# Gate products by seven block products on power-of-two scaled inputs, memory keys ahead of the gates

## What was changed

Ga and gb of a pair of output tiles are formed as a 2 x 2 block product in seven products instead of eight (units gm): rows of the weights and columns of the output are halved, positions are halved (TH = 576), and each product is 8 x 2 matmuls of 288 columns. The inputs' sums x1 to x5 take X scaled by a power of two: xp2 multiplies the 16 rows of X by the exponent part of rbc, the mantissa part stays for the multiplication after the product. The weights' sums gwp, gw1, gw3, gw4 are made per slab in a third buffer, so the gate stage has two buffers left for slabs. The key units K leave the gate stage: four go behind cx4 and cx6, twelve stand between the last conv unit U and the first gate product. The first loads of the attention's keys begin in the mix stage instead of in the gate stage. Cut to its core (the first lines are those of the units' orders on TensorE, ScalarE and VectorE, the later ones those of the engines' programs):

```diff
+K_AFTER = {"cx4": 0, "cx6": 1}
...
+        if n in K_AFTER:
+            o += [("K", 2 * K_AFTER[n]), ("K", 2 * K_AFTER[n] + 1)]
+    o += [("K", n) for n in range(2 * len(K_AFTER), 16)]
     for jj in range(8):
         j = 2 * jj
-        o += [("GA", j), ("GA", j + 1), ("GB", j), ("GB", j + 1), ("K", j), ("K", j + 1)]
+        o += [("gm", h, jj, i) for h in range(2) for i in PRODS]
...
+        o += [("ge2", 0, jj), ("sg", j, 0), ("ge2", 1, jj), ("sg", j + 1, 0), ("sg", j, 1), ("sg", j + 1, 1)]
...
+            if c == 5:
+                o += [("rp", 0), ("rp", 1)]
+        if n in K_AFTER:
+            o += [(m, 2 * K_AFTER[n] + d) for d in range(2) for m in ("Kb", "Ko")]
+    todo = [("xp2", k) for k in range(KC)]
+    todo += [(n, c) for c in range(8) for n in ("x1", "x5", "x2", "x3", "x4")]
+
+    first = 2 * len(K_AFTER)
+    step = -(-len(todo) // (16 - first - 1))
+    for n in range(first, 16):
+        if n > first:
+            o += [("Kb", n - 1), ("Ko", n - 1)]
+        o += todo[step * (n - first):step * (n - first + 1)]
+    o += [("Kb", 15), ("Ko", 15)] + [(n, 0, 0) for n in ("gwp", "gw1", "gw3", "gw4")] + [("rp", 2)]
     for jj in range(8):
         j = 2 * jj
-        o += [("g", j, 0), ("g", j + 1, 0), ("g", j, 1), ("g", j + 1, 1)]
-        o += [("Kb", j), ("Ko", j), ("Kb", j + 1), ("Ko", j + 1)]
-        o += [("ma", j), ("mc", j), ("mm", j), ("ma", j + 1), ("mc", j + 1), ("mm", j + 1)]
+        o += [(n, 0, jj) for n in ("ge5", "gt1", "gt4", "g21")]
+        o += [("gwp", 1, jj), ("gw1", 1, jj)]
+        o += [(n, 0, jj) for n in ("gt3", "g12", "gt7", "n11")] + [("gw3", 1, jj), ("gw4", 1, jj)]
+        o += [(n, 0, jj) for n in ("gt6", "n22")]
+        o += [(n, 1, jj) for n in ("ge5", "gt1", "gt4", "g21", "gt3", "g12", "gt7", "n11", "gt6", "n22")]
+        o += [("ma", j), ("mc", j), ("mm", j), ("ma", j + 1)]
+        if jj < 7:
+            o += [(n, 0, jj + 1) for n in ("gwp", "gw1", "gw3", "gw4")]
+        o += [("mc", j + 1), ("mm", j + 1)]
...
+        if first_gate <= i < first_mix:
+            slab_slot.append((first_gate + (i - first_gate) % 2) % NB)
...
+        def gbank(h, i):
+
+            b = {2: 0, 4: 0, 6: 0, 5: 2, 3: 2, 1: 4, 7: 4}[i]
+            b = b if h == 0 or b == 2 else 4 - b
+            return PS[:, b:b + 2, 0:TQ]
...
+                need = PE[kv_units[i - NKV]] if i >= NKV else PE["mix", i // 3]
...
+                elif kind == "gm":
+                    h, jj, i = u[1], u[2], u[3]
+                    raw = slab(("G", h, jj), 32)
+                    ws = wbuf[:, gsum_slot, :].rearrange("p (k n) -> p k n", k=32)
+                    out, first = gbank(h, i), i in (2, 5, 1, 6)
+                    prev = (1, jj - 1) if h == 0 else (0, jj)
+                    if i == 2:
+                        e.wait_ge(dve_op, DVE["gw1", h, jj])
+                        wt, rhs = ws[:, 8:16, :], [X[:, c, 0:TH] for c in range(8)]
+                        if h:
+                            e.wait_ge(dve_op, DVE["gt7", 0, jj])
+                        elif jj:
+                            e.wait_ge(dve_op, DVE["ma", 2 * jj - 1])
+                        else:
+                            e.wait_ge(dve_op, DVE["ya", 7])
+                            e.wait_ge(dve_op, DVE["xp2", 7])
+                    elif i == 5:
+                        wt, rhs = ws[:, 0:8, :], [X[:, 8 + c, TH:TO] for c in range(8)]
+                        if h:
+                            e.wait_ge(dve_op, DVE["g12", 0, jj])
+                        elif jj:
+                            e.wait_ge(dve_op, DVE["mc", 2 * jj - 1])
...
+                    for c in range(8):
+                        for hf in range(2):
+                            mm = e.matmul(out[:, hf, :], lhsT=wt[:, c, :], rhs=rhs[c][:, hf * TQ:(hf + 1) * TQ],
+                                          start=(first and c == 0), stop=(c == 7), skip_group_check=True)
+                    mm.then_inc(pe_unit, 1)
...
+                elif kind == "ge2":
+                    h, jj = u[1], u[2]
+                    if h:
+                        e.wait_ge(dve_op, DVE["gt4", 0, jj])
+                    elif jj:
+                        e.wait_ge(dve_op, DVE["gt4", 1, jj - 1])
+                    e.wait_ge(pe_unit, PE["gm", h, jj, 2])
+                    e.copy(out=q2(ge), in_=gbank(h, 2)).then_inc(act_op, 1)
...
+                    if n % 2 == 0 and n <= 2 * len(K_AFTER):
+                        c, v = {0: (2, 3), 1: (4, 5)}.get(n // 2, (7, 7))
+                        e.wait_ge(dve_op, DVE["z2", c])
+                        e.wait_ge(act_op, ACT["Vb", v, 1])
...
+                    if u[1] == 0:
+                        e.wait_ge(chunkv_out, 16)
+                        e.tensor_scalar(out=rp32.bitcast(I32), in0=rbc[:, 0:TO].bitcast(I32), scalar1=0x7F800000,
+                                        scalar2=None, op0=ALU.bitwise_and).then_inc(dve_op, 1)
...
+                    e.tensor_tensor(out=X[:, k, 0:TO], in0=X[:, k, 0:TO], in1=rpb, op=ALU.mult).then_inc(dve_op, 1)
+                elif kind in ("x1", "x2", "x3", "x4", "x5"):
+                    c = u[1]
+                    lo, hi = X[:, c, 0:TO], X[:, 8 + c, 0:TO]
+                    if kind == "x1":
+                        e.wait_ge(dve_op, DVE["xp2", 8 + c])
+                        if c == 0:
+                            e.wait_ge(act_op, ACT["pss", 7])
+                        e.tensor_tensor(out=XS[3 * c], in0=lo[:, 0:TH], in1=lo[:, TH:TO], op=ALU.add).then_inc(dve_op, 1)
+                    elif kind == "x5":
+                        e.tensor_tensor(out=XS[3 * c + 1], in0=hi[:, 0:TH], in1=hi[:, TH:TO], op=ALU.add).then_inc(dve_op, 1)
...
+                elif kind in ("gwp", "gw1", "gw3", "gw4"):
+                    h, jj = u[1], u[2]
+                    i = slab_at["G", h, jj]
+                    raw, ws = wbuf[:, slab_slot[i], :], wbuf[:, gsum_slot, :]
+                    if kind == "gwp":
+                        e.wait_ge(w_in[slab_slot[i]], slab_in(i))
+                        if h or jj:
+                            e.wait_ge(pe_unit, PE["gm", 0, jj, 5] if h else PE["gm", 1, jj - 1, 5])
+                        else:
+                            e.wait_ge(pe_unit, PE[slabs[max(n for n in range(i) if slab_slot[n] == gsum_slot)][3]])
+                        e.tensor_tensor(out=ws[:, 0:2 * BLK], in0=raw[:, 0:2 * BLK], in1=raw[:, 2 * BLK:4 * BLK],
+                                        op=ALU.add).then_inc(dve_op, 1)
+                    elif kind == "gw1":
+                        if h or jj:
+                            e.wait_ge(pe_unit, PE["gm", 0, jj, 1] if h else PE["gm", 1, jj - 1, 1])
+                        e.tensor_tensor(out=ws[:, 2 * BLK:3 * BLK], in0=raw[:, 0:BLK], in1=raw[:, BLK:2 * BLK],
+                                        op=ALU.add).then_inc(dve_op, 1)
+                    else:
+                        x, y = (2, 1) if kind == "gw3" else (3, 0)
+                        e.wait_ge(dve_op, DVE["gw1", h, jj])
+                        e.tensor_tensor(out=raw[:, x * BLK:(x + 1) * BLK], in0=raw[:, x * BLK:(x + 1) * BLK],
+                                        in1=raw[:, y * BLK:(y + 1) * BLK], op=ALU.subtract).then_inc(dve_op, 1)
...
+                elif kind == "gt1":
+                    h, jj = u[1], u[2]
+                    e.wait_ge(dve_op, DVE["ge5", h, jj])
+                    e.wait_ge(pe_unit, PE["gm", h, jj, 1])
+                    if jj:
+                        e.wait_ge(dve_op, DVE["mm", 2 * jj - 1])
+                    e.tensor_tensor(out=ghalf(h, 1, 1), in0=gbank(h, 1), in1=q2(ge), op=ALU.subtract).then_inc(dve_op, 1)
+                elif kind == "gt4":
+                    h, jj = u[1], u[2]
+                    e.wait_ge(pe_unit, PE["gm", h, jj, 4])
+                    e.tensor_tensor(out=ghalf(h, 0, 0), in0=gbank(h, 4), in1=q2(ge), op=ALU.subtract).then_inc(dve_op, 1)
+                elif kind in ("g21", "g12"):
+                    h, jj = u[1], u[2]
+                    nt, half = (1, 0) if kind == "g21" else (0, 1)
+                    e.wait_ge(dve_op, DVE["rp", 2])
+                    e.tensor_tensor(out=ghalf(h, nt, half), in0=gbank(h, 4 if nt else 3),
+                                    in1=q2(rbc[:, half * TH:(half + 1) * TH]), op=ALU.mult).then_inc(dve_op, 1)
```

More of the change, by code:

```diff
@@ L8 @@
 BF16 = mybir.dt.bfloat16
+I32 = mybir.dt.int32
 AF = mybir.ActivationFunctionType
@@ L140, in act_order @@
         j = 2 * jj
-        o += [("sg", j, 0), ("sg", j + 1, 0), ("sg", j, 1), ("sg", j + 1, 1)]
+        o += [("ge2", 0, jj), ("sg", j, 0), ("ge2", 1, jj), ("sg", j + 1, 0), ("sg", j, 1), ("sg", j + 1, 1)]
     for k in range(KC):
@@ L254, in slab_order @@
             o.append((("V", s), "w_v", s, ("V", s, 1)))
+        if n in K_AFTER:
+            o.append((("K", K_AFTER[n]), "w_k", K_AFTER[n], ("K", 2 * K_AFTER[n] + 1)))
+    o += [(("K", s), "w_k", s, ("K", 2 * s + 1)) for s in range(len(K_AFTER), 8)]
     for jj in range(8):
```

(170 more changed lines are left out.)

## The computation

```python
def layer(x, ...):
    xn = rmsnorm(x, norm_mix_g)
    u, v, bg, cg, xin, ga, gb = jnp.split(xn @ w_in, IN_SPLITS, axis=-1)
    v = layernorm(v, ln_v_g, ln_v_b)
    y_a = chunk_spatial_gate(u, v, w_spatial, b_spatial)
    conv, conv_state = causal_dwconv(cg * xin, conv_prev, conv_w)
    y_b = bg * conv
    merged = jax.nn.sigmoid(ga) * (y_a @ w_branch_a) + jax.nn.sigmoid(gb) * (y_b @ w_branch_b)
    h = x + merged @ w_mix_out
    h = h + cross_attn(rmsnorm(h, norm_x_g), k_mem, v_mem, w_q, w_x_out)
    return h + jnp.square(jax.nn.relu(rmsnorm(h, norm_mlp_g) @ w_up)) @ w_down
# k_mem = rmsnorm(mem) @ w_k, v_mem = rmsnorm(mem) @ w_v for the prompt group
```

## Baseline

| | |
|---|---|
| median of the timed runs | 2261.46 us |
| profiled execution | 2263.43 us, span of its slowest core 2261.6 us |
| spans of the 8 cores | 2248.9 to 2261.6 us, granted TensorE clock 0.985 to 0.989 |
| TensorE busy | 2170.0 us, 96% of the span |
| VectorE / ScalarE / GpSimd busy | 952.2 / 329.7 / 149.2 us |
| queue of the GpSimd (all weight slabs) | 189.06 MB in 48.4% of 16 engines' span |
| one slab of 1024 KB, issue to landing, MLP down stage | 8.0 us (median) |
| gate stage, 406 to 811 us | TensorE busy 405.00 of 405.00 us, VectorE 117.82 us |

### Profiler output for the unedited kernel

The page is one execution under the profiler, slowest core; times in us unless marked ns, Lnnn a source line. Parts: engine busy times, 40 slices in busy tenths (PEclk is TensorE's granted clock), DMA queues, the critical chain, the costliest instruction groups (busy, mean ns, idle before and its releaser), DMA issues.

```text
span 2261.6 us, 37213 instructions; the slowest of 8 cores (2248.9 to 2261.6 us)
## 1 busy us (share of the span) xinstructions
PE 2170.0 (96%) x15758; PEld 1418.7 (63%) x15758; DVE 952.2 (42%) x1065; ACT 329.7 (15%) x488; POOL 149.2 (7%) x284
## 2 busy tenths in 40 slices
PE   4999999999999999999999899999999999999994
PEld 2656666666666666655665566776677667766783
DVE  1272423232222221125436423762377227722676
ACT  2530100100110112211112411001100110011110
POOL 0000000000000010122222000000000000000000
PEclk8999999999999999999999999999999999999997
DMA  8645455544445496489999133443344434433444
GB/s 203 147 87 96 80 99 93 97 83 91 87 82 101 82 194 148 84 138 168 165 157 154 31 74 69 81 76 60 72 75 75 75 65 75 80 64 73 75 75 168
DMA packets 51281, 226.18 MB, mean 100 GB/s; under 512 B 6192, under 2 KB 8624, under 8 KB 32304
## 3 DMA queue, kind: packets, MB, share of 16 engines
q0 software_dynamic: 40320, 189.06, 48.4%
q1 hardware_dynamic: 10800, 34.75, 4.7%
HBM read 400.63 MB, written 12.20 MB: 183 GB/s over the span
## 4 chain that ended last, share of the span: by engine, by line
PE 92%; DMA 3%; DVE 2%; issue 1%; ACT 1%; DVEq 0%; SPq 0%; ACTq 0%; POOLq 0%
PE PS L609 63%; PE PS L956 19%; DMA Z<-xT 2%; PE PS L641 2%; PE PS L724 1%; PE PS L712 1%; PE PS L762 1%; PE PS L873 1%; DVE BIG L1553 1%; DMA UW<-cv 1%; PE PS L785 1%; PE PS L847 0%; PE PS L799 0%; PE PS L837 0%; ACT UW L995 0%
## 5 line engine op out<-in xcount | busy, mean ns | idle before, releaser
L609 PE MATMUL PS<-BIG,wbuf 128*128 128x384 bf16 (+1 forms) x3840 | 634.9, 327 | 1.2 <-ACT UW L1084 1.2
L609 PE MATMUL PS<-Z,wbuf 128*128 128x384 bf16 x3648 | 599.0, 327 | 0.0
L609 PEld LDWEIGHTS PS<-BIG,wbuf 128*128 128x128 bf16 x3840 | 375.6, 98 | 253.4 <-issue 2.6
L609 PEld LDWEIGHTS PS<-Z,wbuf 128*128 128x128 bf16 x3648 | 355.7, 98 | 234.2 <-issue 2.3
L956 PE MATMUL PS<-M,wbuf 128*128 128x288 bf16 x2048 | 261.5, 286 | 0.1
L609 PE MATMUL PS<-M,wbuf 128*128 128x384 bf16 x1344 | 228.5, 326 | 4.1 <-DVE BIG L1386 1.9
L956 PEld LDWEIGHTS PS<-M,wbuf 128*128 128x128 bf16 x2048 | 200.3, 98 | 51.1 <-issue 0.3
L1467 DVE SCALAR_TENSOR_TENSOR UW<-PS,rbc 128x1152 f32<-128x1152 f32 x64 | 86.9, 1357 | 325.1 <-PE PS L609 316.0
L956 PE MATMUL PS<-UW,wbuf 128*128 128x288 bf16 x1536 | 199.7, 286 | 0.0
L1133 ACT ACTIVATE M<-UW 128x1152 bf16<-128x1152 f32 x64 | 74.5, 1164 | 748.8 <-DVE UW L1467 748.8
L609 PEld LDWEIGHTS PS<-M,wbuf 128*128 128x128 bf16 x1344 | 127.3, 97 | 85.3 <-issue 6.0
(11 more groups left out here) (192 smaller groups left out, 1307.5 us busy)
## 6 DMA issues: line engine op xcount, KB each, us to landing
wbuf<-w_up POOLq DMA_DIRECT2D x32, 1024.0 KB, 8.1
wbuf<-w_down POOLq DMA_DIRECT2D x32, 1024.0 KB, 8.0
Z<-xT SPq DMA_DIRECT2D x16, 577.0 KB, 10.6
BIG<-xT SPq DMA_DIRECT2D x16, 576.0 KB, 7.8
y<-BIG SPq DMA_DIRECT2D x16, 576.0 KB, 5.7
wbuf<-w_cx POOLq DMA_DIRECT2D x8, 1024.0 KB, 9.6
wbuf<-w_v POOLq DMA_DIRECT2D x8, 1024.0 KB, 12.2
wbuf<-w_bu POOLq DMA_DIRECT2D x8, 1024.0 KB, 10.5
```

What stands on the lines that cost most here:

```text
L609: m = e.matmul(a[:, t, 0:w], lhsT=wb[:, k0 + k, col:col + P], rhs=src[:, k0 + k, t * NW:t * NW + w], start=(k == 0), stop=(k == nk - 1))
```

## Timing with the edit

Change in run time: +0.37%.

The kernel after takes 2269.68 us (median of 5 runs, 2267.81 to 2272.08) beside 2261.46 us for the kernel before on the same chip: ratio 1.0037, 95% interval 1.0027 to 1.0048. It is 8.2 us slower; 6 us faster was forecast, and the time lies just above the top of the range (2269). The profiled execution has spans of 2259.0 to 2270.3 us over the cores and a granted clock of 0.976 to 0.980.

The account below looks back on a forecast made before the run. TensorE was taken to bound the kernel where the change acts. Gates save 31.9 us, 22 us idle before them leaves 10, 4 us of small losses leaves about 6: 2255.5 us, range 2245 to 2269.

Parts of the forecast that it names:

- 32 gate units of 48 wide matmuls (384 columns) give way to 1792 narrower ones (288 columns), 31.9 us less: Gate stage: 251.4 us of TensorE matmuls are replaced by narrower ones taking 219.5 us, 31.9 us less.
- Some 43 us from the last conv unit to the first gate product, 22 of them idle: Before the gates: VectorE prepares inputs for some 43 us; key units cover 21 us, TensorE idles about 22.
- just keeping up: Before the gates: slabs landing in 8 to 10 us should just keep up with VectorE's pace.
- Small waits in the conv stage, tight places in the gate stage and a short fall of the clock, 4 us together: Conv and gate stages: small waits, tight last accumulations before a pass's second gate and a clock fall after idling cost 4 us.
- The strongest way to the other side: Gate stage: second gate's slab lands after 11 us, not 8, costing about 2.5 us per pass and at first gate; near 2272 us.
- the 10 us that were left: Whole kernel: gain remaining after 22 us of TensorE idling before the gates is taken from the gates' 31.9 us saving.

## Afterwards

### Why the prediction was wrong

The change made the kernel 8.2 us slower (2269.68 us against 2261.46) where 6 us faster was forecast. **The main cause is a wait that was taken as small and was not looked up in the order of the engines: in the conv stage the two pairs of key units wait for PSUM banks that ScalarE empties late, 4.8 and 4.9 us, and behind each wait TensorE's clock is for most of the pair at its lower level (granted 0.59 over the first), so that the pairs take 6.05 and 5.97 us instead of 3.49.** Together 14.7 us. With nothing changed but the place of that emptying in ScalarE's order, ahead of its work for the conv units cx4 and cx6, the waits were gone, both pairs took 3.49 us, and the kernel took 2256.04 us (ratio to before 0.9976, interval 0.9965 to 0.9988). That is the side that was forecast and nearly the time, 2255.5. That it is so near is in part luck: the gates saved 5.0 us less than was reckoned, and the small waits outside these two cost less than the 4 us set down for them.

Point by point:

- *32 gate units of 48 wide matmuls (384 columns) give way to 1792 narrower ones (288 columns), 31.9 us less.* Nearly right in mechanism and size. The chain shows 43.50 us a pass instead of 47.13 without keys, 29.0 us in eight passes instead of 31.9. The first pass gives 2.1 back: it begins behind the half-idle stretch, at a granted clock of 0.83 over its first 14.4 us. 26.9 us in all.
- *Some 43 us from the last conv unit to the first gate product, 22 of them idle.* The size was right (41.8 and 20.9 us), the reason only half. It had been put down to VectorE, which scales and adds the inputs, with the slabs "just keeping up". VectorE's work was mis-sized: 42 us were reckoned, and it was busy for 36.4 us there. The sum had taken whole durations end to end, while the half-width sums, at 0.45 us each, start 0.37 us apart (445.27, 445.64, 446.01 us). With the scalings and sums cut to two columns the stretch still took 40.75 us on the slowest core (1.9 us less than in the kernel after in the mean of the cores) and the kernel 2269.53 us. With all the keys taken out of the conv stage, so that two more slabs land in the stretch, it grew by 12.6 us, 6.3 each. The slabs of weights hold it at nearly the same length as VectorE would: in the kernel after, the first weight sum waits 2.2 us for its slab with VectorE's other work there done.
- *Small waits in the conv stage, tight places in the gate stage and a short fall of the clock, 4 us together.* This is the step that failed. The conv stage alone lost 15.9 us, 14.7 of them on the two key pairs, which had been given no term of their own. The diff names both conditions of a pair, and one is the emptying of the memory values V3 (for the other pair V5). In ScalarE's order that stands behind the work for the next cx unit, which cannot start before the last matmul of that unit. It could be read off before: the keys came straight behind the very unit that held up the emptying, with no unit between them to hide it. In the kernel before a whole unit of TensorE (B, 7.88 us) runs before those banks are wanted again, and no wait stands there.
- *The strongest way to the other side: the second gate's slab lands late, 2.5 us a pass, 2272 us.* The measured time came near it, by luck: the mechanism cost next to nothing. (Its eight times 2.5 us give 2272 only on top of the 10 us that were left before the 4 us of small waits; on top of the forecast they give 2275.5.) On the slowest core TensorE waited 1.4 us in all seven later passes together, 0.2 each, and for the last branch sum (L1548), not for a slab. On core 6 the chain of three passes ran through the second gate's slab, w_gb, landed in about 10 us. Two passes with one such landing between them, 556.63 to 644.33 us, are 87.70 us instead of 87.00, so it cost 0.7 us.

The DMA part has a page that bears on it: in the Trainium skill, "DMA: Bandwidth & Descriptors", section Specifications, the limit from HBM for one core is about 358 GB/s. In the trace of the kernel without the input sums, in the stretch in front of the gates, the weights' queue put down 6.02 MB of bf16 in 41 us, which were read as twice as many bytes of float32. That is an estimate of 294 GB/s read, with the DMA engines at 0.95: below the page's figure, and the trace alone does not say which of the two is the limit.

On the late emptying the Trainium skill bears too: "PSUM — Partial Sum Buffer", section Engine vs sequencer instructions, has ScalarE's queue as strictly first in, first out. The trace agrees: ScalarE was idle for 30.46 us, in the last 17.7 of them with the banks of V3 finished, and emptied them only behind its work for cx4.

### What to carry to other kernels

When a unit is moved between two others, look up for each of its waits where the awaited operation stands in its own engine's order, and what that one waits for in turn. A wait that was free because another unit covered it is paid in full once the new unit stands directly behind its cause, and here part of it was paid again at the lower clock. Where a stretch is priced by one engine, price the slabs that must land in it as well, each with the traffic it shares the engines with: two floors at nearly the same height look like one, and taking one away gained nothing here that the kernel's time shows.

### What the runs showed of the hardware

- A short wait cost more than its length. After 4.78 us without matmuls the next 6.2 us had a granted clock of 0.59, and 32 matmuls of 256 columns took 6.05 us; without the wait the same 32 took 3.49 us. The wait so cost half of its own length again on this core, and over all cores (5.3 to 6.1 us a pair) at least a third.
- Slabs of 1 MB that land in 8.3 us (median) when little else is under way took 12.8 to 16.3 us where the chains in front of the gates pass through them, with two and more of them in flight and a DMA share of 0.88 to 0.97; two further slabs lengthened that stretch by 12.6 us.
